# Exchanging VectorE's and GpSimd's sums in the seven-product MLP of a hybrid decoder step

**Profile.** The page is one execution under the profiler, slowest core; times in us unless marked ns, Lnnn a source line. Parts: engine busy times, 40 slices in busy tenths (PEclk is TensorE's granted clock), DMA queues, the critical chain, the costliest instruction groups (busy, mean ns, idle before and its releaser), DMA issues.

```text
span 2078.2 us, 34535 instructions
## 1 busy us (share of the span) xinstructions
PE 2034.9 (98%) x14124; PEld 1793.7 (86%) x14124; DVE 1294.2 (62%) x2253; ACT 741.3 (36%) x1427; POOL 317.8 (15%) x404
## 2 busy tenths in 40 slices
PE   8999999999999999999999999999999999999997
PEld 8988787768769999999899986798888888888886
DVE  2026767647652566767421425768888888888867
ACT  3126777755422444544221112132223222222223
POOL 0012000001320221311000000011123211132207
PEclk9899999999999999999999999999999999999999
DMA  8423010218572221222211214121111211111112
GB/s 212 130 63 132 12 40 13 91 66 282 207 248 52 57 58 47 63 58 59 65 51 42 65 46 143 41 71 41 41 51 41 71 42 41 43 49 61 41 41 82
DMA packets 140745, 159.12 MB, mean 77 GB/s; under 512 B 25842, under 2 KB 122443, under 8 KB 135724
## 3 DMA queue, kind: packets, MB, share of 16 engines
q1 hardware_dynamic: 132556, 114.14, 18.1%
q0 software_dynamic: 8032, 42.78, 6.6%
HBM read 141.32 MB, written 19.76 MB: 78 GB/s over the span
## 4 chain that ended last, share of the span: by engine, by line
PE 89%; DVE 5%; SPq 2%; ACT 2%; DMA 1%; issue 1%; DVEq 0%; POOL 0%; ACTq 0%; POOLq 0%
PE PS L996 52%; PE PS L1751 12%; PE PS L1238 4%; PE PS L1326 3%; PE PS L1218 3%; PE PS L1645 2%; PE PS L1190 2%; PE PS L1192 1%; PE PS L1311 1%; DVE arena L2945 1%; PE PS L1553 1%; PE PS L1737 1%; PE PS L1247 1%; SPq L846 1%; DMA arena<-in_cache_sel_kv,arena 1%
## 5 line engine op out<-in xcount | busy, mean ns | idle before, releaser
L996 PE MATMUL PS<-x_low,w_high_mlp 128*128 128x344 f32 x1056 | 337.7, 320 | 0.0
L2945 DVE TENSOR_TENSOR arena<-arena,PS 128x512 f32<-128x512 f32 x336 | 225.1, 686 | 96.0 <-PE PS L1751 89.3
L996 PE MATMUL PS<-x_high,w_low 128*128 128x344 f32 x768 | 246.0, 320 | 0.0
L996 PE MATMUL PS<-x_high,w_high_mlp 128*128 128x344 f32 x720 | 231.3, 321 | 0.0
L996 PEld LDWEIGHTS PS<-x_low,w_high_mlp 128*128 128x128 f32 x1056 | 198.3, 188 | 3.1
L996 PE MATMUL PS<-x_low,w_high_hgrn 128*128 128x344 f32 x600 | 191.8, 320 | 0.0
L2105 ACT ACTIVATE aT<-PS 128x344 f32<-128x344 f32 x90 | 41.0, 456 | 372.8 <-PE PS L996 313.9
L1751 PE MATMUL PS<-w_down_parts_high,hidden_parts_high 128*128 128x512 f32 x392 | 155.7, 397 | 1.0
L1751 PE MATMUL PS<-w_down_parts_high,hidden_parts_low 128*128 128x512 f32 x392 | 154.4, 394 | 0.0
L996 PE MATMUL PS<-x_high_a,w_low 128*128 128x344 f32 x480 | 153.4, 320 | 0.0
L996 PE MATMUL PS<-x_high_b,w_low 128*128 128x344 f32 x468 | 149.6, 320 | 0.0
(11 more groups left out here) (471 smaller groups left out, 5048.9 us busy)
## 6 DMA issues: line engine op xcount, KB each, us to landing
wring<-in_w_in SPq DMA_DIRECT2D x100, 256.0 KB, 3.4
wring<-in_w_up SPq DMA_DIRECT2D x64, 256.0 KB, 3.3
arena<-in_w_down SPq DMA_DIRECT2D x16, 1024.0 KB, 4.9
arena<-in_x_prompt SPq DMA_DIRECT2D x16, 512.0 KB, 3.6
x_high_kept<-x_high_att SPq DMA_DIRECT2D x1, 4128.0 KB, 14.4
arena<-in_w_out SPq DMA_DIRECT2D x2, 2048.0 KB, 7.9
out<-in_cache_win_kv SPq DMA_DIRECT2D x1, 4088.0 KB
out<-arena SPq DMA_DIRECT2D x7, 512.0 KB
```

Of the source, the lines that this page charges most:

```text
L996: mm = pe.matmul(out, w, x, start=(start and k == 0 and i == 0), stop=(stop and k == tiles - 1 and i == 2))
L2945: ins = dve.tensor_tensor(y, y, sums, ALU.subtract if m == 4 else ALU.add)
```

**Starting point.**

| | before |
|---|---|
| median of 3 runs | 2074.99 us |
| the profiled execution, its time / its span | 2080.01 / 2078.2 us |
| mean granted TensorE clock | 0.993 |
| TensorE busy | 2034.9 us (98%) |
| VectorE busy | 1294.2 us (62%) |
| ScalarE busy | 741.3 us (36%) |
| GpSimd busy | 317.8 us (15%) |
| chain that ended last, by engine | PE 89%, DVE 5%, SPq 2%, ACT 2% |

**Reference program.**

```python
# D_MODEL = 1024, D_FF = 4096, all float32
x1 = layer_norm(ALPHA * x + mix, ln1_g, ln1_b)
h = einsum('bsf,fd->bsd', square(relu(einsum('bsd,df->bsf', x1, w_up))), w_down)
y = layer_norm(ALPHA * x1 + h, ln2_g, ln2_b)
```

**Patch.** VectorE makes the hidden sums right behind each quarter square; GpSimd, which made them, makes the weight sums that VectorE made. GpSimd's weight sums wait also for VectorE's low parts of the group before.

```diff
             def square_quarters(g, p):
...
                 dve.tensor_tensor(hp_raw[p][:, 0:4, :].rearrange("p (j h) t -> p j h t", j=2), u, u, ALU.mult).then_inc(sq_dve, 1)
+                dve.wait_ge(sq_dve, 4 * g + p + 1)
+                h, n = hp_raw[p], 4 * (4 * g + p)
+                dve.tensor_tensor(h[:, 5, :], h[:, 1, :], h[:, 0, :], ALU.subtract).then_inc(l2_g, 1)
+                dve.tensor_tensor(h[:, 4, :], h[:, 0, :], h[:, 2, :], ALU.add).then_inc(l2_g, 1)
+                dve.wait_ge(l2_g, n + 1)
+                dve.tensor_tensor(h[:, 6, :], h[:, 2, :], h[:, 5, :], ALU.subtract).then_inc(l2_g, 1)
+                dve.wait_ge(l2_g, n + 3)
+                dve.tensor_tensor(h[:, 7, :], h[:, 3, :], h[:, 6, :], ALU.subtract).then_inc(l2_g, 1)
...
-            def weight_sums(g):
-                dve.wait_ge(wd_in[g % 2], 16 * (g // 2 + 1))
-                if g:
-                    dve.wait_ge(dn_ps, product(g, 0, 0))
-                w, n = ws_raw, 4 * g
-                dve.tensor_tensor(w[:, 0, :], wd_raw[:, 0, :], wd_raw[:, 1, :], ALU.subtract).then_inc(y_g, 1)
...
-            weight_sums(0)
...
                 if g >= 2:
-                    weight_sums(g - 1)
                     quarters_low(g - 1)
...
-            def hidden_sums(g, p):
-                pool.wait_ge(sq_dve, 4 * g + p + 1)
...
+            def weight_sums(g):
+                pool.wait_ge(wd_in[g % 2], 16 * (g // 2 + 1))
+                if g:
+                    pool.wait_ge(dn_ps, product(g, 0, 0))
+                    pool.wait_ge(wdl_dve, 3 * g)
+                w, n = ws_raw, 4 * g
+                pool.tensor_tensor(w[:, 0, :], wd_raw[:, 0, :], wd_raw[:, 1, :], ALU.subtract).then_inc(y_g, 1)
+                pool.wait_ge(y_g, n + 1)
+                pool.tensor_tensor(w[:, 1, :], wd_raw[:, 2, :], w[:, 0, :], ALU.subtract).then_inc(y_g, 1)
+                pool.wait_ge(y_g, n + 2)
+                pool.tensor_tensor(w[:, 2, :], w[:, 1, :], wd_raw[:, 3, :], ALU.subtract).then_inc(y_g, 1)
+                pool.tensor_tensor(w[:, 3, :], wd_raw[:, 2, :], wd_raw[:, 0, :], ALU.subtract).then_inc(y_g, 1)
 
             for g in range(NS):
-                for p in range(3):
-                    hidden_sums(g, p)
-                hidden_sums(g, 3)
+                weight_sums(g)
```

**After the run.** New time over old: 1.0187, so slower.

The changed kernel takes 2113.51 us (median of 3 runs, 2109.22 to 2121.58) where the kernel before took 2074.99 us. The ratio is 1.0187, with a 95% interval of 1.0162 to 1.0211: about 38.5 us slower.

The account below looks back on a forecast made before the run. TensorE was taken to bound the MLP, busy almost without a gap. One stall of 1.1 us in each of 13 groups adds 14 us, with no gain from GpSimd's sums: 2089 us, range 2084 to 2096.

Parts of the forecast that it names:

- the first stall: Block p = 3: four sums behind the square delay addition 2 and product 5 by 1.1 us, 13 times, 14 us.
- So no second stall, or a small one.: Next additions: VectorE some 1.4 us later, but TensorE 1.1 us later too and 0.77 us was idle.
- GpSimd's part: Four weight sums, at most 7.4 us from 1648, end by 1656, some 6 us before TensorE needs them; no gain.
- VectorE's gain when GpSimd leaves: Strongest way to end not slower: faster squares, sums and additions shrink the delay to the gap, 2076 us; same 0.05.

**Why the prediction was right in direction and wrong in size.**

**The main cause.** VectorE came too late twice in each of 13 groups, and TensorE, which bounds the MLP, waited for it: 2.9 us a group (46.6 against 43.7 us), 37.7 us in all. A group is the MLP's work on 256 hidden channels. 1.05 us of it came from the hidden sums standing between two additions that free PSUM banks, as the group took 44.75 us with GpSimd's weight sums replaced by memsets. The other 1.85 us appeared when GpSimd's weight sums ran beside VectorE: three VectorE sums then took 1.26 to 1.38 us instead of 0.28, and VectorE was 3.1 us later at the additions of the next block.

**Right: the first stall.** The prediction said that four sums of 0.28 us behind a square delay the next addition by 1.0 to 1.1 us, and with it product 5, which needs the PSUM bank that this addition frees, 13 times, for 14 us. The trace has sums of 0.28 to 0.29 us and a wait of 1.13 us. With memsets in place of GpSimd's sums, so that only this stall was left, the kernel took 2089.1 us, ratio 1.0067; the forecast for the change itself was 2089, so its number is the time of a kernel without the second stall.

**Wrong: "So no second stall, or a small one."** The step added 4.3 us of sums to VectorE, took off 2.94 us of weight sums, and found 0.77 us of idle time and 1.1 us of TensorE's own delay to cover the difference of 1.4 us. That balance holds when nothing holds VectorE up: with memsets on GpSimd there was no second stall, and VectorE still idled 0.97 us ahead of its additions. It left out a term of 3.1 us, VectorE waiting for GpSimd's sums, more than twice the 1.4 us it was weighing. (The 2.94 us itself held some such slowing: with GpSimd idle the four weight sums take 2.65 us.) Of the 3.1 us, 0.97 went into that idle time; TensorE stalled for 1.41 us; the remaining 0.7 us or so were covered by the products that TensorE makes in the other banks before it needs the first one back.

**Wrong: GpSimd's part was costed only by whether it is ready in time.** Its four sums took 1.3 to 1.6 us each and did end early enough (at 1706.4 us in the trace, 6.6 us before TensorE began the next block at 1713.0), as forecast. But their cost was not their own end; it was what they did to VectorE meanwhile. The rows of the kernel before already held the sign: beside GpSimd's short sums of 0.46 us, VectorE's squares took 0.81 and 1.01 us instead of 0.69.

```profile
1645.72 0.46 POOL L3184 TENSOR_TENSOR arena<-arena 128x128 f32<-128x128 f32 x1
1645.91 0.81 DVE L2871 TENSOR_TENSOR arena<-aT 128x512 f32<-128x512 f32 x1
...
1647.84 1.01 DVE L2871 TENSOR_TENSOR arena<-aT 128x512 f32<-128x512 f32 x1
1647.85 0.46 POOL L3184 TENSOR_TENSOR arena<-arena 128x128 f32<-128x128 f32 x1
```

Those were read as VectorE's gain when GpSimd leaves, and not carried over to GpSimd's new work of 1.3 us apiece.

**The stalls are not independent.** With the hidden sums moved behind the last addition the first stall went, and the second grew from 1.41 to 1.73 us: the kernel took 2115.1 us, ratio 1.019, no better than the change. About 9 us of that are a TensorE clock that fell to half for about 3.4 us behind six of the 13 stalls. Only with both causes taken away did the time return, to 2077.5 us (ratio 1.0006, 0.9985 to 1.0027), with the weight sums left out. And with all sums on VectorE and GpSimd idle it took 2114.6 us (1.0167): giving back 3.1 us of waiting and taking up the weight sums, 2.65 us with GpSimd idle, shortens a group only from 46.60 to 46.15 us. The whole times do not show this gain; in the profiled executions the part ahead of the MLP groups took 11 us longer in that kernel than in the changed one (1385.0 against 1373.8 us), and from there to the end it lost 32.0 us where the changed kernel lost 37.9. So it is VectorE's time from one block to the next that decides, and the waiting for GpSimd used up what the exchange was to free.

**Not tried:** GpSimd's sums at a time when VectorE only reads PSUM. That the wait comes from the inputs in SBUF and not from something else in GpSimd's sums rests on the run with memsets, which are also shorter (0.53 against 1.3 us), and on the additions from PSUM that kept their length.

**What to carry to other kernels.**

Before work is moved to GpSimd, look at what VectorE runs in the same stretch: where both read SBUF, and VectorE has two inputs there, a VectorE operation can last until GpSimd's ends, as 0.28 us became 1.3 us here. The profile shows this as a longer operation and not as a wait, so compare the durations of the same operation with and without GpSimd beside it. A chain of small operations belongs behind the additions that free PSUM banks, not between them, if VectorE has the time there (44.75 us a group became 43.70 with memsets on GpSimd), and every delay has to be followed to the next place where the two engines meet, with its length there. Removing one stall is worth only what the next one does not take back.

**What the runs showed of the hardware.**

A VectorE 128x128 operation on two SBUF inputs took 0.28 us alone and 1.26 to 1.38 us when a GpSimd 128x512 sum was running; a GpSimd sum that met a VectorE square took 1.64 us instead of 1.30. With GpSimd memsets of 128x512 (0.53 us) in their place the same VectorE operation took 0.28 to 0.29 us in every group. The Trainium skill, page "SBUF — State Buffer", section "Who interferes with whom", says that such an operation contends with a GpSimd instruction that reads SBUF and not with one that only writes it; both halves are seen here.

With the hidden sums moved behind the last addition, the granted TensorE clock fell to 0.50 (1.2 GHz) for about 3.4 us. TensorE stalled once a group there, for 1.73 to 1.77 us. Behind six of the 13 stalls the clock fell, 0.4 to 1.5 us after matmuls had begun again, and behind the others it did not; it was 1.00 before a fall and again after it. It cost 1.5 us a group (47.44 against 45.94 us), nearly as much as the stall. With stalls of 1.13 and 1.41 us, in the changed kernel, there was no such fall: 12 of the 13 group lengths read are within 0.1 us of 46.6, and the first, 47.3 us, is a longer one in the kernel before too (46.2 against 43.7 us).
